# Weaving a pair's score parts among the units of the pair behind it, in the attention stage of a hybrid decoder block

## The chip, the cores and the metric

The kernel runs on one core of a Trainium2 chip, as one launch. The metric is the device time of that launch in microseconds (us). TensorE does the matrix products and transposes, VectorE (DVE) and ScalarE (ACT) the elementwise work and the reductions, GpSimd (POOL) some elementwise work beside them, and SyncE (SP) issues most of the DMAs. Each engine takes its instructions in the order in which the program wrote them, and waits on semaphores that the others count up.

## The reference

One decoder layer over 2048 positions of width 1024: an RMS norm, one wide projection, a convolution branch, a sparse attention branch, gates that merge the two, an output projection, and a SwiGLU feed-forward with its own norm. The part that matters here is the attention of eight heads of 64 over one shared key and value head. An indexer has chosen up to 256 keys for each query before:

```python
att = jnp.einsum('bqhd,bqkd->bhqk', qb, k_sel).astype(jnp.float32) * (HEAD_DIM ** -0.5)
dist = (t[None, :, None] - idx).astype(jnp.float32)
att = att - slopes[None, :, None, None] * dist[:, None]
att = jnp.where(valid, att, -jnp.inf)
p = jax.nn.softmax(att, axis=-1).astype(v.dtype)
return jnp.einsum('bhqk,bqkd->bqhd', p, v_sel)
```

The kernel gathers nothing. It computes the scores against all keys up to the query and adds a mask that holds the distance penalty and a very large value at every key that was not chosen.

## The kernel before

The sequence is cut into four groups `g` of 512 queries, each of four blocks of 128. A group goes through phase A (projections, convolution, indexer scores, choice of keys), phase C (attention, merge, output projection) and phase F (feed-forward). The change is in the attention loop of phase C, which every engine runs in its own order.

**Pairs.** The loop goes over 16 pairs of a query block and two heads, block by block: iteration `i` is block `i // 4` and heads `2 * (i % 4)` and the next one; `e` is 0 or 1 for the head in the pair. In iteration `i` the scores of pair `i` are made, and the pair `lag` iterations behind is finished. `lag` is 2 in groups 0 and 1, where four pairs' probabilities fit into their buffer, and 1 in groups 2 and 3, where two fit (`ways`, L241).

**Scores.** A block at place `b` in the sequence has `(b + 1) * 128` keys. A head's scores are made in parts of at most 1024 keys (`parts_of`, L267): one part in groups 0 and 1, two in groups 2 and 3. TensorE makes a part in one of two score buffers of PSUM (L1523 to L1528), two products for each 512 keys. VectorE adds the mask, scales, writes the result to the buffer of probabilities and reduces to the row's extreme (L1223); a head's second part takes the first one's extreme as its start and so waits for it. A score buffer is free again when VectorE has done that. Then ScalarE takes the exponential of the whole row in place, with its sum (L797).

**Units.** The finished probabilities are transposed in units of up to two tiles of 128 keys, for both heads at once (`slots`, L252). A pair with `n` tiles has 1, 1, 2, 2 units in group 0, then 3, 3, 4, 4, then 5, 5, 6, 6, then 7, 7, 8, 8 over the four blocks. A unit `k` goes through four steps: TensorE transposes it into one of two PSUM banks (L1482; it waits for both exponentials of its pair and for the low part of unit `k - 2`), ScalarE copies it out, rounded (L784), VectorE makes the low part, which is the rest (L1232), and TensorE multiplies the values by both parts (L1501, L1502), two units later in its own order. `slots` also cuts a pair's units in two halves, the first one the larger or equal.

**Finishing a pair.** VectorE takes the reciprocal of the pair's two sums (L1245). ScalarE spreads it over 64 columns for each head (`spread_sums`, L765, two activations at L771). TensorE spreads that over the partitions after the pair's last unit (L1506), ScalarE copies two pieces of the result out (`bc_copy`, L753, at L762 and L763, after the copy of the third unit behind the pair's last), and VectorE adds and scales into the attention output (`weigh`, L1179, at L1189 and L1191, after the low part of that same unit).

**Marks.** VectorE also turns the next block's choice of keys into a mask, in four steps to each 512 keys (`mark`, L936). In an iteration that does so, one step follows each of the first low parts, and what is left follows at the end. GpSimd completes the mask (L493, L497). In group `g` the first `g + 1` pairs of each of the first three blocks carry marks.

**The order within an iteration.** It is written by hand, and alike on the three engines. For each of the two heads: first the score parts of head `e` of pair `i`, all of them, then half `e` of the units of pair `i - lag`. On VectorE the reciprocal stands after the first half's units. On ScalarE the exponential of head `e` stands after the copies of half `e`, and the two spreads after the first copy of the second half. For a pair of eight units, on TensorE, with S for a score part, T for a unit's transposes and V for a unit's products with the values:

```
S00 S01 T0 V-2 T1 V-1 T2 V0 T3 V1 S10 S11 T4 V2 T5 V3 T6 V4 T7 V5
```

Of the kernel before, what the change touches and what calls it, by code (L numbers as in the profile page):

```python
# [23 lines left out]
def build_block(nc, A):  # L24
# [4 lines left out]
    P = 128  # L29
# [91 lines left out]
    with ctx:  # L121
# [141 lines left out]
        PAIRS = RT * HEADS // 2  # L263

# [24 lines left out]
        def place(k, end):  # L289

            return end % 4 if k % 4 == 2 and k >= end - 3 else k % 4
# [284 lines left out]
        def _(act):  # L576
# [49 lines left out]
            for ph, g in ORDER:  # L626
# [121 lines left out]
                elif ph == "C":  # L748
# [24 lines left out]

                    for i in range(PAIRS + lag):
                        for e in range(2):
                            banks = at[i - lag, e] if i >= lag else range(0)
                            for u, k in enumerate(banks):
                                w = table[k][2] * 2 * P
                                act.wait_ge(pt_psum, PT_BASE[g] + k + 1)
                                if k >= 4:  # L780

                                    moved = place(k, len(table)) != k % 4
                                    act.wait_ge(pt_used, PT_BASE[g] + (len(table) - 3 if moved else k - 3))
                                nc.scalar.activation(pt_hl(g, k, len(table), 0, w), PS[:, 4 + k % 2, 0:w], ACT.Copy).then_inc(pt_hi, 1)  # L784
                                bc_copy(k - 3)
                                if e == 1 and u == 0:
                                    spread_sums(PAIRS * g + i - lag)
                            if i >= lag and e == 1 and not banks:
                                spread_sums(PAIRS * g + i - lag)
                            if i < PAIRS:  # L790

                                n = (RT * g + i // (HEADS // 2) + 1) * P
                                act.wait_ge(s_masked, part(g, i, e, parts_of(g) - 1) + 1)
                                if e == 0 and i >= held:
                                    act.wait_ge(recip_done, PAIRS * g + i - held + 1)
                                row = prob(g, i, e)[:, 0:n]
                                nc.scalar.activation(row, row, ACT.Exp, bias=mx[:, i % held, e:e + 1], scale=-1.0,  # L797
                                                     accum_out=den[:, i % held, e:e + 1]).then_inc(exp_done, 1)
# [804 lines left out]
```

## Time and profile before

| | us |
|---|---|
| median of 3 runs | 3543.65 (3542.46 to 3550.31) |
| the profiled execution, its own time | 3540.12 |
| its span, first to last instruction | 3538.3 |
| TensorE busy | 3230.5 (91%) |
| VectorE busy | 2150.4 (61%) |
| ScalarE busy | 1187.3 (34%) |
| GpSimd busy | 710.5 (20%) |

The profile is that of one execution. Busy time is the sum over the whole span, in which stages of different kinds follow one another, so a stage's own limit has to be read from its own stretch. Matmuls are pipelined: a matmul of 512 columns is shown with some 390 ns, while the next one starts some 230 ns after it. PEclk is the share of TensorE's clock that was granted in a stretch; the mean over the span is 0.97. Starts and durations in a timeline are in us; instructions of one kind that follow each other directly are merged into one row with their count, and square brackets hold the idle time of the engine before the row and what ended it.

### The profile page before, as it was taken

Reading aid. Unit: us, or ns where it says so; the run is one execution under the profiler, and the core shown is the slowest. Engines: PE = TensorE matmul, PEld = TensorE weight load, DVE = VectorE, ACT = ScalarE, POOL = GpSimd, SP = SyncE. Lnnn points to the kernel's source line nnn. Section 1 sums busy time; section 2 is a strip of 40 time slices with the busy share of each in tenths; the row PEclk is TensorE's granted clock in tenths of the full one; section 3 lists DMA queues with packets and bytes.
Section 4 is the critical chain, followed back from the end, with each engine's and each line's share of the span. In section 5 each row is a group of like instructions: output and inputs, shape, how many; then the busy total and the mean of one; then the engine's idle time right before and its main releaser. Section 6 shows DMA issues by size and latency. Waiting matters only on the chain.

```text
span 3538.3 us, 41577 instructions
## 1 busy us (share of the span) xinstructions
PE 3230.5 (91%) x15045; PEld 2644.6 (75%) x15045; DVE 2150.4 (61%) x3645; ACT 1187.3 (34%) x2030; POOL 710.5 (20%) x482
## 2 busy tenths in 40 slices
PE   6991899999998899999998789999999877889998
PEld 5861688778887788768887678876888766768886
DVE  2758727598506827599954972759999888720001
ACT  3341541253334631261112653127111155521111
POOL 3420210035765000001212300000221231002212
PEclk9995999999998999999999999999999989999999
DMA  6970566579994365535554126552555500255554
GB/s 215 310 237 0 192 250 211 194 234 290 289 296 167 132 226 205 183 147 190 191 196 154 46 110 226 205 182 101 192 194 196 189 33 10 99 199 193 191 194 169
DMA packets 177565, 640.14 MB, mean 181 GB/s; under 512 B 11293, under 2 KB 95305, under 8 KB 115560
## 3 DMA queue, kind: packets, MB, share of 16 engines
q1 hardware_dynamic: 160512, 574.66, 47.1%
q10 hardware_dynamic: 16872, 63.01, 4.6%
q8 instruction: 121, 1.98, 0.2%
q14 instruction: 60, 0.49, 0.0%
HBM read 476.14 MB, written 161.48 MB: 180 GB/s over the span
## 4 chain that ended last, share of the span: by engine, by line
PE 63%; DVE 18%; issue 12%; ACT 4%; DMA 2%; POOL 0%; DVEq 0%; ACTq 0%; SPq 0%; POOLq 0%
PE PS L1363 14%; PE PS L1334 13%; PE PS L1336 13%; PE PS L1335 13%; DVE probs L1223 4%; DVE flags L1130 2%; DVE PT L1232 2%; DVE W L1232 1%; PE PS L1348 1%; PE PS L1349 1%; PE PS L1482 1%; PE PS L1350 1%; DVE W L1115 1%; DVE ties L956 1%; PE PS L1317 1%
## 5 line engine op out<-in xcount | busy, mean ns | idle before, releaser
L1130 DVE TENSOR_SCALAR_CACHE_REDUCE flags<-W,cand 128x1408 uint8<-128x1408 f32 (+3 forms) x462 | 683.5, 1479 | 53.8 <-DVE cand L1157 40.0
L1363 PE MATMUL PS<-WS,HT 128*128 128x512 f32 x2088 | 483.3, 391 | 5.2 <-POOL WS L443 3.0
L1363 PEld LDWEIGHTS PS<-WS,HT 128*128 128x128 f32 x2088 | 394.3, 189 | 88.2 <-issue 3.7
L1334 PE MATMUL PS<-HF,WS 128*128 128x512 f32 x1072 | 417.9, 390 | 4.5 <-DVE HF L930 2.6
L1335 PE MATMUL PS<-HF,WS 128*128 128x512 f32 x1072 | 417.5, 389 | 0.0
L1336 PE MATMUL PS<-HF,WS 128*128 128x512 f32 x1072 | 417.5, 389 | 0.0
L514 POOL TENSOR_TENSOR TMP<-TMP 128x512 f32<-128x512 f32 x88 | 113.2, 1287 | 1513.9 <-ACT TMP L866 1513.9
L443 POOL TENSOR_TENSOR WS<-RAW,WS 128x1024 fp32r<-128x1024 f32 x116 | 278.1, 2397 | 615.3 <-ACT WS L586 585.4
L1334 PE MATMUL PS<-HT,WS 128*128 128x512 f32 x824 | 325.4, 395 | 0.0
L1336 PE MATMUL PS<-HT,WS 128*128 128x512 f32 x824 | 321.2, 390 | 0.0
L1335 PE MATMUL PS<-HT,WS 128*128 128x512 f32 x824 | 321.0, 390 | 0.0
L1482 PE MATMUL PS<-ident,probs 128*128 128x128 f32 x1088 | 181.7, 291 | 100.4 <-DVE PT L1232 56.0
L1299 DVE TENSOR_TENSOR attn<-PS,XR 128x1024 f32<-128x1024 f32 x16 | 18.9, 1219 | 365.6 <-PE PS L1363 365.4
L1334 PEld LDWEIGHTS PS<-HF,WS 128*128 128x128 f32 x1072 | 201.4, 188 | 47.4 <-issue 3.1
L586 ACT ACTIVATE WS<-RAW 128x1024 fp32r<-128x1024 f32 x116 | 122.8, 1059 | 331.8 <-PE PS L1336 159.6
L1336 PEld LDWEIGHTS PS<-HF,WS 128*128 128x128 f32 x1072 | 201.4, 188 | 41.8
L1335 PEld LDWEIGHTS PS<-HF,WS 128*128 128x128 f32 x1072 | 201.4, 188 | 41.5
L1526 PE MATMUL PS<-KH,QS 128*128 128x512 f32 (+3 forms) x320 | 133.6, 417 | 106.8 <-DVE mx L1223 71.7
L1482 PEld LDWEIGHTS PS<-ident,probs 128*128 128x128 f32 x1088 | 129.7, 148 | 129.4 <-issue 107.1
L998 DVE SCALAR_TENSOR_TENSOR PS<-W,cw,PS 128x512 f32<-128x512 f32 x336 | 221.9, 742 | 0.2 <-issue 0.2
L1363 PE MATMUL PS<-W,HT 128*128 128x512 f32 x792 | 184.9, 389 | 0.0
L797 ACT ACTIVATE probs<-probs,mx 128x128 f32<-128x128 f32 (+15 forms) x128 | 153.3, 1198 | 85.5 <-DVE mx L1223 85.3
(218 smaller groups left out, 6039.9 us busy)
## 6 DMA issues: line engine op xcount, KB each, us to landing
WS<-split_weights_scratch SPq DMA_DIRECT2D x234, 1024.0 KB, 4.8
split_weights_scratch<-WS SPq DMA_DIRECT2D x116, 1024.0 KB, 5.0
W<-split_weights_scratch SPq DMA_DIRECT2D x114, 1024.0 KB, 4.8
RAW<-in_w_in SPq DMA_DIRECT2D x34, 512.0 KB, 6.0
RAW<-in_w_ffn_gate SPq DMA_DIRECT2D x22, 512.0 KB, 6.3
RAW<-in_w_ffn_up SPq DMA_DIRECT2D x22, 512.0 KB, 6.3
RAW<-in_w_ffn_down SPq DMA_DIRECT2D x22, 512.0 KB, 5.7
W<-in_x ACTq DMA_DIRECT2D x4, 2048.0 KB, 11.9
```

The source lines that it names most:

```text
L443: nc.gpsimd.tensor_tensor(out=WS[:, slot, 1, :], in0=RAW[:, slot, :], in1=WS[:, slot, 0, :].bitcast(f32), op=ALU.subtract).then_inc(w_lo, 1)
L586: nc.scalar.activation(WS[:, slot, 0, :], RAW[:, slot, :], ACT.Copy).then_inc(w_hi, 1)
L797: nc.scalar.activation(row, row, ACT.Exp, bias=mx[:, i % held, e:e + 1], scale=-1.0, accum_out=den[:, i % held, e:e + 1]).then_inc(exp_don ...
L998: nc.vector.scalar_tensor_tensor(out=TAPSUM[:, c, :], in0=GLU[:, c, ds(k0 + i, ROWS)], scalar=cw[:, c, ds(k0 + i, 1)], in1=TAPSUM[:, c, :] ...
L1130: step(nc.vector.tensor_scalar(flags[:, 0:n], SC[:, t, 0:n], cand[:, t:t + 1].bitcast(f32), 0.0, op, ALU.add, accum_out=count[:, t:t + 1]))
L1223: nc.vector.tensor_tensor_reduce(out=prob(g, i, e)[:, s:s + w], in0=score_bank(r)[:, 0:w], in1=M[:, b % RT % 2, s:s + w].bitcast(f32), sca ...
L1334: mm(PS[:, bank, :], wh, src[:, 0, k, :], start=k == 0, stop=False)
L1335: mm(PS[:, bank, :], wh, src[:, 1, k, :], start=False, stop=False)
L1336: ins = mm(PS[:, bank, :], wl, src[:, 0, k, :], start=False, stop=k == KD - 1)
L1363: ins = mm(PS[:, 2 * t + half, :], lhs, split(c, w_part)[:, half * 512:(half + 1) * 512], start=first and part == 0 and w_part == 0, stop= ...
L1482: ins = nc.tensor.transpose(PS[:, 4 + k % 2, (2 * a + e) * P:(2 * a + e + 1) * P], prob(g, i, e)[:, (k0 + a) * P:(k0 + a + 1) * P], ident[ ...
L1526: mm(o, lhs, KH[:, s:s + w], start=True, stop=False)
```

## The change

A new function `woven` gives each iteration one order for all three engines. All units of the older pair, both halves, are dealt out over the score parts of the two heads: after each part come some units, the last part is followed by three (or by all, if there are no more than three), and the rest is spread evenly over the parts before it. Score parts therefore stand apart with units between them where there are units enough. The iterations behind the last pair, which have no scores, take all units in one go.

On ScalarE, the exponential of a head comes right after the copy of the first unit behind the head's last part (at once, if no unit stands there), and the spreads come after all that belongs to the first head. On VectorE the reciprocal stands, as before, after what belongs to the first head, and TensorE follows the same order. Nothing is computed otherwise, and no buffer changes its size.

```diff
+        def woven(g, i, e, lag, at):
+
+            n = parts_of(g)
+            ks = range(at[i - lag, 0].start, at[i - lag, 1].stop) if i >= lag else range(0)
+            if i >= PAIRS:
+                return [(None, ks if e == 0 else range(0))]
+            rest = max(0, len(ks) - 3)
+            cut = [rest * v // (2 * n - 1) for v in range(2 * n)] + [len(ks)]
+            return [(v, ks[cut[n * e + v]:cut[n * e + v + 1]]) for v in range(n)]
...
                     for i in range(PAIRS + lag):
                         for e in range(2):
-                            banks = at[i - lag, e] if i >= lag else range(0)
-                            for u, k in enumerate(banks):
-                                w = table[k][2] * 2 * P
-                                act.wait_ge(pt_psum, PT_BASE[g] + k + 1)
-                                if k >= 4:
-
-                                    moved = place(k, len(table)) != k % 4
-                                    act.wait_ge(pt_used, PT_BASE[g] + (len(table) - 3 if moved else k - 3))
-                                nc.scalar.activation(pt_hl(g, k, len(table), 0, w), PS[:, 4 + k % 2, 0:w], ACT.Copy).then_inc(pt_hi, 1)
-                                bc_copy(k - 3)
-                                if e == 1 and u == 0:
-                                    spread_sums(PAIRS * g + i - lag)
-                            if i >= lag and e == 1 and not banks:
+                            for v, ks in woven(g, i, e, lag, at):
+                                exp_due = v is not None and v + 1 == parts_of(g)
+                                for k in ks:
+                                    w = table[k][2] * 2 * P
+                                    act.wait_ge(pt_psum, PT_BASE[g] + k + 1)
+                                    if k >= 4:
+
+                                        moved = place(k, len(table)) != k % 4
+                                        act.wait_ge(pt_used, PT_BASE[g] + (len(table) - 3 if moved else k - 3))
+                                    nc.scalar.activation(pt_hl(g, k, len(table), 0, w), PS[:, 4 + k % 2, 0:w], ACT.Copy).then_inc(pt_hi, 1)
+                                    bc_copy(k - 3)
+                                    if exp_due:
+                                        exponential(i, e)
+                                        exp_due = False
+                                if exp_due:
+                                    exponential(i, e)
+                            if i >= lag and e == 0:
                                 spread_sums(PAIRS * g + i - lag)
...
-                                for v in range(parts_of(g)):
+                            for v, ks in woven(g, i, e, lag, at):
+                                if v is not None:
                                     s, w = part_span(b, v)
...
-                            if i >= lag:
-                                for k in at[i - lag, e]:
+                                for k in ks:
...
-                                for v in range(parts_of(g)):
+                            for v, ks in woven(g, i, e, lag, at):
+                                if v is not None:
                                     r = part(g, i, e, v)
...
-                            if i >= lag:
-                                for k in at[i - lag, e]:
+                                for k in ks:
                                     transposes(k)
                                     values(k - 2)
```

`exponential(i, e)` is the exponential's old code, with its old waits, as a function. The two pieces after ScalarE's are VectorE's, the last two TensorE's.

## Rows read from the trace of the kernel before

**Rows 1.** Busy time in four stretches: us, PE, PEld, DVE, ACT, POOL, PEclk, DMA.

```profile
337.78:398.00 60.22, 46.05 (x252) 37.59 (x252) 48.33 (x156) 47.89 (x151) 6.70 (x8) 0.84 0.20 77
1099.60:1209.90 110.30, 90.05 (x577) 79.78 (x577) 102.69 (x210) 81.56 (x186) 33.84 (x27) 0.88 0.20 77
1916.00:2094.70 178.70, 136.44 (x897) 119.31 (x897) 153.00 (x322) 116.18 (x222) 39.78 (x33) 0.96 0.11 43
2830.00:3076.30 246.30, 193.33 (x1216) 171.24 (x1216) 199.41 (x368) 145.94 (x250) 43.80 (x37) 0.91 0.08 30
```

**Rows 2.** Chain of waits, 1170 to 1190 us (group 1), its shares by line.

```profile
by line: DVE probs L1223 43.7%; DVE PT L1232 21.0%; DVE W L1232 18.4%; DVE attn L1191 7.1%; issue 5.7%; DVE PS L1189 5.5%; DVE rs L1245 1.4%; DVE mx L1223 0.3%
```

**Rows 3.** Timeline of VectorE, group 1, one iteration: start, us, instruction.

```profile
1188.59 0.16 DVE L1245 RECIPROCAL rs<-den 128x2 f32<-128x2 f32 x1
1188.66 1.21 DVE L1223 CUSTOM_DVE_ANT_0 probs<-PS,QI 128x1024 f32<-128x1024 f32 x1
...
1189.79 0.69 DVE L1232 TENSOR_TENSOR W<-PS,W 128x512 fp32r<-128x512 f32 x1
1190.40 0.41 DVE L1189 TENSOR_TENSOR PS<-PS,attn 64x256 f32<-64x256 f32 x1
...
1191.48 0.69 DVE L1232 TENSOR_TENSOR W<-PS,W 128x512 fp32r<-128x512 f32 x1
...
1194.42 0.16 DVE L1245 RECIPROCAL rs<-den 128x2 f32<-128x2 f32 x1
```

**Rows 4.** Timeline of ScalarE, group 1, the same iteration.

```profile
1188.98 0.60 ACT L784 ACTIVATE W<-PS 128x512 fp32r<-128x512 f32 x1
1189.60 0.38 ACT L762 ACTIVATE attn<-PS 64x256 f32<-64x256 f32 x1
1189.99 0.28 ACT L763 ACTIVATE attn<-PS 128x128 f32<-128x128 f32 x1
1190.17 0.58 ACT L771 ACTIVATE attn<-ones,rs 128x64 f32<-128x64 f32 x2
1190.64 0.59 ACT L784 ACTIVATE W<-PS 128x512 fp32r<-128x512 f32 x1
1191.12 1.15 ACT L797 ACTIVATE probs<-probs,mx 128x1024 f32<-128x1024 f32 x1
...
1192.25 1.32 ACT L784 ACTIVATE PT<-PS 128x512 fp32r<-128x512 f32 x2
```

**Rows 5.** Timeline of VectorE, group 0, from one reciprocal to the next.

```profile
385.24 0.17 DVE L1245 RECIPROCAL rs<-den 128x2 f32<-128x2 f32 x1
385.32 0.67 DVE L1223 CUSTOM_DVE_ANT_0 probs<-PS,QI 128x512 f32<-128x512 f32 x1
...
389.14 0.17 DVE L1245 RECIPROCAL rs<-den 128x2 f32<-128x2 f32 x1
```

**Rows 6.** Groups of instructions by form: ScalarE's exponentials; busy us, mean ns of one.

```profile
L797 ACT ACTIVATE probs<-probs,mx 128x2048 f32<-128x2048 f32 x8 | 16.0, 2003 | 0.0
...
L797 ACT ACTIVATE probs<-probs,mx 128x768 f32<-128x768 f32 x8 | 7.5, 933 | 5.1 <-DVE mx L1223 5.1
```

**Rows 7.** Timeline of VectorE, group 2, two reciprocals in a row, 12 tiles.

```profile
2056.44 0.17 DVE L1245 RECIPROCAL rs<-den 128x2 f32<-128x2 f32 x1
...
2067.53 0.17 DVE L1245 RECIPROCAL rs<-den 128x2 f32<-128x2 f32 x1
```

**Rows 8.** Timeline of VectorE, group 3, two reciprocals in a row, 16 tiles.

```profile
3044.02 0.15 DVE L1245 RECIPROCAL rs<-den 128x2 f32<-128x2 f32 x1
...
3057.68 0.15 DVE L1245 RECIPROCAL rs<-den 128x2 f32<-128x2 f32 x1
```

**Rows 9.** Timeline of TensorE, group 3: transposes before and after an idle stretch.

```profile
2985.01 0.63 PE L1482 MATMUL PS<-ident,probs 128*128 128x128 f32 x4 [0.57 <-DVE W L1232]
...
2988.78 1.09 PE L1482 MATMUL PS<-ident,probs 128*128 128x128 f32 x4 [2.66 <-DVE PT L1232]
```

More of the change, by code:

```diff
@@ L772, in spread_sums, with exponential @@
                                                  scale=rs[:, n % 2, f:f + 1]).then_inc(rsb_ready, 1)
+                    def exponential(i, e):
+                        n = (RT * g + i // (HEADS // 2) + 1) * P
+                        act.wait_ge(s_masked, part(g, i, e, parts_of(g) - 1) + 1)
+                        if e == 0 and i >= held:
+                            act.wait_ge(recip_done, PAIRS * g + i - held + 1)
+                        row = prob(g, i, e)[:, 0:n]
+                        nc.scalar.activation(row, row, ACT.Exp, bias=mx[:, i % held, e:e + 1], scale=-1.0,
+                                             accum_out=den[:, i % held, e:e + 1]).then_inc(exp_done, 1)
@@ L788, in _ @@
-                            if i >= lag and e == 1 and not banks:
-                                spread_sums(PAIRS * g + i - lag)
[L790 to L798, printed above, removed]
+                            for v, ks in woven(g, i, e, lag, at):
[13 more added lines that the diff above has]
+                                    exponential(i, e)
@@ L1237, in _ @@
                                     weigh(k - 3)
+                            if i >= lag:
                                 if e == 0:
```

## The prediction

> **What bounds the kernel now.** I read the stretches of the four attention stages first, one per group of 512 queries [rows 1]; the change touches nothing outside them. They last 60, 110, 179 and 246 us, 595 of the 3538 us span. VectorE is the busiest engine in all four: it works 102.7 of 110.3 us in group 1, but leaves 25.7 us idle in group 2 and 46.9 in group 3. So group 1 has nothing to win, and groups 2 and 3 have 72.6 us that a better order could win at most. Next the chain of waits in a steady stretch of group 1 [rows 2]: every step on it with a name is VectorE's, so ScalarE and TensorE are hidden there. Then the queues of VectorE and ScalarE through one iteration there [rows 3, 4]: one pair from reciprocal to reciprocal takes 5.83 us, and the work in it fills it.
>
> I use letters. R0, R1: VectorE's masked reduction of a head's scores (L1223). E0, E1: its exponential (L797). C and L: ScalarE's copy (L784) and VectorE's low part (L1232) of one unit of the older pair. W: the weighing of a finished pair (L1189 to L1191), which waits for B, two copies (L762, L763). D: reciprocal (L1245); X: the two spreads (L771), which wait for D.
>
> From start to start [rows 3, 4]: R of 1024 columns 1.13, its result at 1.21; L 0.60; W 1.08; D 0.07; on ScalarE C 0.62 (0.48 when an exponential follows), B 0.57, X 0.47, E of 1024 columns 1.13. VectorE's sum in group 1 is 2 x 1.13 + 4 x 0.60 + 1.08 + 0.07 = 5.81 of the 5.83. This order works because each exponential has other units' copies ahead of it in ScalarE's queue, done before VectorE asks for them.
>
> **The change, part by part.** No instruction is added or dropped, no DMA is moved, and SP's and POOL's queues keep their order (POOL's mask work waits for the last mark, which still has the rest of the iteration behind it); I cost those at nothing. What moves is where scores and exponentials stand.
>
> *Group 1* has one score part per head, so the cut gives zero or one unit between the two parts and three behind the second. For four units ScalarE's queue becomes C0, E0, X, C1, E1, C2, B, C3, and VectorE's R0, L0, D, R1, L1, L2, W, L3. Now C1 stands behind E0 and X, and C2 behind E1, and VectorE has only 0.60 of L1 to do while E1 and C2 run. X is a new wait at this place, with all the second head's copies queued behind it; here D is done before E0 ends (1.13 + 0.60 + 0.07 + 0.16 against 1.21 + 1.13), so X costs its 0.47 and no wait. The path through one iteration: R0 1.21, E0 1.13, X 0.47, C1 0.48, E1 1.13, C2 0.62, B 0.57, W 1.08, L3 0.60, sum 7.29, and about 0.03 at each of five changes of engine: 7.4 instead of 5.83, so +1.6. Six iterations have four units; four of them have narrower rows or a one-tile last unit, so I take 1.5: +9 us. The eight iterations with three units have no unit before E0: VectorE needs L0, which waits for R0, E0, X and C0. At 768 columns E is 0.93 [rows 6] and R about 0.87 (scaled from 1024): 0.94 + 0.92 + 0.47 + 0.60 = 2.93, against R0 + D + R1 = 1.81 of own work: 1.1 idle. Then L1 waits for C1 behind E1: 0.48 + 0.92 + 0.60 = 2.0 from C0's start, 0.8 beyond L0, and about 0.4 where a mark fills it (half of them). That is 1.5 to 1.9 each, mean 1.7, less some 0.1 idle now: +13. Group 1: **+22** (bounds +15, if ScalarE's copies start earlier than I have them, and +27).
>
> *Group 0* now turns in 3.90 us [rows 5]. For two units ScalarE's queue becomes E0, X, C0, B, E1, C1. Path: R0 0.67 [rows 5], E0 0.70 (0.72 by the scale of rows 4 and 6), X 0.47, C0 0.62, B 0.57, E1 0.70, C1 0.60, L1 0.60: 4.93, with changes of engine 5.0, +1.1. Two iterations have these sizes, four are narrower (+0.7), and the eight with one unit take 0.2 longer each by the same path: **+7** (bounds +3 and +10).
>
> *Group 2*, two parts per head. The chance is real here: parts stand apart, so the second reduction no longer follows the first directly. Six units at 12 tiles: ScalarE C0, C1, E0, X, C2, B, C3, E1, C4, C5; VectorE R00, L0, R01, L1, D, R10, L2, W, R11, L3, L4, L5. E of 1536 columns is 1.57 (between 1.15 and 2.00 [rows 4, 6]). Path: R00 1.13, L0 0.60, R01 0.75, E0 1.55, X 0.47, C2 0.60, L2 0.69, W 1.08, R11 0.75, E1 1.55, C4 0.60, L4 0.60, L5 0.60: 10.97, with 0.2 of changes 11.2. Now: 11.09 [rows 7]. So the hole moves (from behind the two reductions to behind E1) and does not close. I take **+1** for the stage (bounds -7 and +8, half a us a pair).
>
> *Group 3*, eight units at 16 tiles: here two units follow the first head's second part, so C2 stands behind E0, and X, which needs D, waits until W is over, with C3 queued behind it. Path: R00 1.13, L0 0.60, R01 1.21, E0 1.98, C2 0.60, L2 0.69, W 1.08, D 0.17 to its result, X 0.47, C3 0.60, L3 and L4 1.20, R11 1.21, E1 1.98, C6 0.60, L6 and L7 1.20: 14.72, with changes 14.9 instead of 13.66 [rows 8]: +1.25 for each of four pairs, +5. In the other twelve iterations VectorE also marks keys for the next block, and these marks stand in the holes; I take no change there, between -0.7 and +0.7 each. Group 3: **+5** (bounds -4 and +14).
>
> TensorE's place: its idle time before a transpose in group 3 reaches 2.66 us, and the four transposes behind it took 1.09 us instead of 0.63, at the lower of the clock's two levels, 1.2 instead of 2.4 GHz [rows 9]. In my walk those gaps become several of 1 to 1.6 us. I take no clock gain in groups 2 and 3, and no loss in groups 0 and 1, where the transposes have slack. The Trainium skill (TensorE: Matmul & The Clock Gate, section HAM oscillation — how this bites in real kernels) says that repeated idle gaps drop the array to half rate and that every restart pays anew; by that rule the shorter gaps would give back about 0.5 us in each of some ten pairs of group 3, and the sum would be 5 lower.
>
> The tail of each stage: the last pair's spread now follows all its units, under 0.2 us each: nothing.
>
> **The sum.** 22 + 7 + 1 + 5 = +35. The profiled execution took 3540.1 us, so 3575; it stands 3.5 below the median of the three runs, 3543.65, so on their scale **3578**.
>
> **The rivals.**
> *Faster.* If ScalarE runs so far ahead that the exponentials' place doesn't matter, the spread parts only help: VectorE no longer waits behind two reductions, and half of the 72.6 us in groups 2 and 3 [rows 1] goes, with group 1 unharmed: -36, 3508. For it: ScalarE is busy only 59 to 65% there. Against it: an exponential cannot start before its reduction ends, and the copy behind it in the queue can't pass it. It decides by whether C2 starts before E0 ends. Chance 0.10.
> *No change to tell.* A gain of 25 in groups 2 and 3 (the marking pairs lose their long gaps, and the clock stays high) pays for groups 0 and 1: 3544, give or take 7, which is the 0.2% that a measurement of this kernel can tell. Chance 0.10.
> *Slower still.* In groups 0 and 1 TensorE now waits more and shows a mean clock of 0.84 and 0.88 already [rows 1]. If it stays low there, each unit's transposes come 0.46 later, which counts in the eight three-unit iterations and, with later low parts, in half the others: about +8 to +15 more, 3590. Chance 0.13.
> *The weave hardly happens.* In groups 0 and 1 it can't, with one part a head: that is in my forecast, not beside it.
>
> **How the numbers follow.** My forecast, +15 to +50, has 0.67. Faster 0.10 and same 0.10 as above; the rest, 0.80, is slower. The bounds of the four terms added as independent give about +-16; that is 3562 to 3594. I reach to 3556 below (groups 0, 1 and 3 all at their lower bounds would be 20 less, 3558) and to 3598 above, which takes in most of the clock rival.
>
> **What would show it.** Right: group 1's stage near 132 us with VectorE's busy time still 103, its idle time now ended by ScalarE's copies (L1232 waiting for L784), and 7.2 to 7.5 us from reciprocal to reciprocal at four units; group 0 near 67; group 3's last pairs near 14.9. Wrong: group 1 at 110, or waits of L1232 no longer than now, or reciprocals in group 2 and 3 under 10 and 12.5 us apart at full width.

## The result, and the profile after

| | before | after |
|---|---|---|
| median, us | 3544.99 (3542.46 to 3550.31, 4 runs) | 3583.19 (3581.68 to 3584.03, 4 runs) |
| ratio, 95% interval | 1 | 1.0105 (1.0093 to 1.0117) |
| span of the profiled execution | 3538.3 | 3581.4 |
| stage of group 0, 1, 2, 3 | 60.3, 108.8, 177.6, 244.3 | 71.9, 131.3, 178.0, 246.4 |

The change makes the kernel 38.2 us slower by the medians, 1.05%. A stage is counted here from the start of its first reduction to the end of the last product that spreads a reciprocal, a us or two tighter than the stretches of [rows 1] in groups 1 to 3. The four stages differ by +11.6, +22.4, +0.5 and +2.0 us, together +36.5. The spans of the profiled executions lie 43.1 apart; the other 6.6 lie between the stages and, 3.2 of them, behind the last one. In kernels whose code for a stage is that of before, group 0 took 60.3 to 61.8, group 1 108.8 to 110.2, so some 1.5 us of a stage is chance. In groups 2 and 3, kernels with the same code differ by up to 2.8 us (before and e2 below, after and e1, c2 and c4), so their +0.5 and +2.0 can't be told from no change.

In the changed kernel the reduction R is L1239, the exponential E L791, the copy C L805, the low part L L1247, the weighing W L1204 and L1206, its two copies B L772 and L773, the reciprocal D L1261, the spreads X L781, the transposes L1498. First the four stages by windows (answers to rows 1):

```profile
338.04:409.97 71.93, 47.00 (x252) 38.64 (x252) 48.72 (x155) 47.06 (x150) 7.03 (x8) 0.80 0.17 68
1113.48:1244.73 131.25, 93.22 (x572) 82.28 (x571) 101.91 (x208) 79.76 (x185) 31.36 (x23) 0.88 0.15 60
1953.08:2131.11 178.03, 136.76 (x891) 117.66 (x890) 151.15 (x319) 113.71 (x221) 38.66 (x33) 0.95 0.11 42
2870.12:3116.49 246.37, 187.21 (x1212) 160.74 (x1210) 197.14 (x366) 144.90 (x249) 41.83 (x32) 0.95 0.07 27
```

VectorE and ScalarE are busy for about as long as in [rows 1]; group 1 is 22 us longer with VectorE's 102 us unchanged. All that was added is idle time. The chain of waits in a steady stretch of group 1, 1206 to 1226 us (answers to rows 2), by line:

```profile
by line: issue 33.6%; ACT probs L791 20.7%; DVE W L1247 17.4%; ACT W L805 7.4%; DVE PS L1204 6.5%; DVE probs L1239 6.1%; DVE attn L1206 5.5%; ACT attn L781 4.8%; DVE mx L1239 1.1%; ACT PT L805 1.0%; ACTq L804 0.4%; ACTq L771 0.2%
```

In [rows 2] every named step was VectorE's. Now ScalarE's exponential (20.7%), copies (8.4% in two groups) and spreads (4.8%) are on it. The reductions' fall from 43.7% to 6.1% says less: a third of this chain is "issue", time for which the view names no cause, and one such piece runs from 1216.28 to 1217.36, while a first reduction was running. The timeline of VectorE through the iteration with four units that answers to [rows 3]:

```profile
1217.96 0.15 DVE L1261 RECIPROCAL rs<-den 128x2 f32<-128x2 f32 x1
1218.04 1.20 DVE L1239 CUSTOM_DVE_ANT_0 probs<-PS,QI 128x1024 f32<-128x1024 f32 x1
...
1219.72 0.69 DVE L1247 TENSOR_TENSOR PT<-PS,PT 128x512 fp32r<-128x512 f32 x1 [0.47 <-ACT PT L805]
1221.33 0.69 DVE L1247 TENSOR_TENSOR W<-PS,W 128x512 fp32r<-128x512 f32 x1 [0.92 <-ACT W L805]
1222.03 0.42 DVE L1204 TENSOR_TENSOR PS<-PS,attn 64x256 f32<-64x256 f32 x1
...
1225.46 0.15 DVE L1261 RECIPROCAL rs<-den 128x2 f32<-128x2 f32 x1
```

And of ScalarE through the same iteration (answers to rows 4):

```profile
1217.48 1.15 ACT L791 ACTIVATE probs<-probs,mx 128x1024 f32<-128x1024 f32 x1 [1.27 <-DVE mx L1239]
1218.54 0.19 ACT L791 ACTIVATION_READ_ACCUMULATOR probs<-probs,mx 128x1 f32 x1
1218.63 0.57 ACT L781 ACTIVATE attn<-ones,rs 128x64 f32<-128x64 f32 x2
1219.11 0.57 ACT L805 ACTIVATE PT<-PS 128x512 fp32r<-128x512 f32 x1
1219.59 1.14 ACT L791 ACTIVATE probs<-probs,mx 128x1024 f32<-128x1024 f32 x1
1220.63 0.19 ACT L791 ACTIVATION_READ_ACCUMULATOR probs<-probs,mx 128x1 f32 x1
1220.72 0.58 ACT L805 ACTIVATE W<-PS 128x512 fp32r<-128x512 f32 x1
```

And TensorE's transposes of the unit that the last of these copies takes:

```profile
1218.19 0.63 PE L1498 MATMUL PS<-ident,probs 128*128 128x128 f32 x4 [0.33 <-DVE PT L1247]
```

The reader is to put the three side by side. The copy at 1219.11 stands behind an exponential and the spreads; VectorE's low part of it waits 0.47. The copy at 1220.72 has had its transposes since 1218.82 and follows the second exponential with no idle time before it: only its place in the queue held it back, and its low part waits 0.92. From reciprocal to reciprocal it is 7.50 us, against 5.83 in [rows 3]. The Trainium skill (PSUM — Partial Sum Buffer, section Engine vs sequencer instructions) says that the queues of ScalarE and VectorE are strictly first in, first out; these rows agree.

The view that tells most is VectorE's groups of instructions, with the idle time ahead of each and what ended it (busy us, mean ns, then idle us by releaser). Low parts in group 1, before and then after:

```profile
L1232 DVE TENSOR_TENSOR PT<-PS,PT 128x512 fp32r<-128x512 f32 (+1 forms) x29 | 18.6, 667 | 2.7 <-ACT PT L784 2.7
L1232 DVE TENSOR_TENSOR W<-PS,W 128x512 fp32r<-128x512 f32 (+1 forms) x27 | 16.9, 628 | 1.3 <-ACT W L784 1.0
```

```profile
L1247 DVE TENSOR_TENSOR PT<-PS,PT 128x512 fp32r<-128x512 f32 (+1 forms) x29 | 19.2, 669 | 13.6 <-ACT PT L805 13.4
L1247 DVE TENSOR_TENSOR W<-PS,W 128x512 fp32r<-128x512 f32 (+1 forms) x27 | 17.0, 630 | 11.7 <-ACT W L805 11.4
```

From 4.0 to 25.3: these 21.3 us are nearly all of the stage's 22.4. The waits of the reductions rise from 3.9 to 5.0. Now low parts and reductions in group 3, where the stage hardly changed; before, then after:

```profile
L1232 DVE TENSOR_TENSOR PT<-PS,PT 128x512 fp32r<-128x512 f32 (+1 forms) x61 | 40.3, 676 | 8.1 <-ACT PT L784 7.6
L1223 DVE CUSTOM_DVE_ANT_0 probs<-PS,QI 128x1024 f32<-128x1024 f32 x32 | 38.9, 1216 | 19.0 <-PE PS L1527 19.0
L1232 DVE TENSOR_TENSOR W<-PS,W 128x512 fp32r<-128x512 f32 (+1 forms) x59 | 38.7, 659 | 16.1 <-ACT W L784 15.8
L1223 DVE CUSTOM_DVE_ANT_0 probs<-PS,QI,first_top 128x640 f32<-128x640 f32 (+3 forms) x32 | 34.7, 1084 | 4.7 <-PE PS L1527 0.2
```

```profile
L1247 DVE TENSOR_TENSOR PT<-PS,PT 128x512 fp32r<-128x512 f32 (+1 forms) x61 | 41.2, 678 | 11.7 <-ACT PT L805 11.6
L1239 DVE CUSTOM_DVE_ANT_0 probs<-PS,QI 128x1024 f32<-128x1024 f32 x32 | 38.7, 1210 | 6.2 <-PE PS L1544 6.2
L1247 DVE TENSOR_TENSOR W<-PS,W 128x512 fp32r<-128x512 f32 (+1 forms) x59 | 38.3, 661 | 32.8 <-ACT W L805 32.5
L1239 DVE CUSTOM_DVE_ANT_0 probs<-PS,QI,first_top 128x640 f32<-128x640 f32 (+3 forms) x32 | 34.5, 1077 | 0.5
```

An unchanged stage hides two large changes here. The waits for scores fall from 23.7 to 6.7 us: score parts that stand early among the units do what the diff suggests. The waits of low parts for copies rise from 24.2 to 44.5. Group 2 has the same, smaller: 10.0 to 5.2, and 13.9 to 19.5.

### The profile page after: what moved, and what is told of

Its sections match the earlier page's. It is cut to its first block, busy times and chain, and to the rows that moved or that the text cites. A ratio compares the mean times of both kernels' runs of the same rounds, so it can differ in the third digit from the quotient of the medians.

```text
span 3581.4 us, 41577 instructions
## 1 busy us (share of the span) xinstructions
PE 3237.2 (90%) x15045; PEld 2641.2 (74%) x15045; DVE 2149.0 (60%) x3645; ACT 1186.2 (33%) x2030; POOL 708.4 (20%) x482
## 4 chain that ended last, share of the span: by engine, by line
PE 61%; DVE 17%; issue 14%; ACT 5%; DMA 2%; POOL 1%; DVEq 0%; ACTq 0%; SPq 0%; POOLq 0%
PE PS L1379 14%; PE PS L1350 13%; PE PS L1351 13%; PE PS L1352 13%; DVE probs L1239 3%; DVE flags L1145 2%; DVE W L1247 1%; DVE W L1130 1%; PE PS L1364 1%; PE PS L1365 1%; PE PS L1366 1%; DVE PT L1247 1%; DVE ties L971 1%; PE PS L1333 1%; PE PS L1498 1%
## 5 line engine op out<-in xcount | busy, mean ns | idle before, releaser
L1498 PE MATMUL PS<-ident,probs 128*128 128x128 f32 x1088 | 182.6, 291 | 128.7 <-DVE W L1247 63.4
L1498 PEld LDWEIGHTS PS<-ident,probs 128*128 128x128 f32 x1088 | 131.2, 149 | 168.4 <-issue 157.5
L791 ACT ACTIVATE probs<-probs,mx 128x128 f32<-128x128 f32 (+15 forms) x128 | 153.7, 1201 | 185.2 <-DVE mx L1239 184.9
```

The source lines that it names most:

```text
L1498: ins = nc.tensor.transpose(PS[:, 4 + k % 2, (2 * a + e) * P:(2 * a + e + 1) * P], prob(g, i, e)[:, (k0 + a) * P:(k0 + a + 1) * P], ident[ ...
```

## The experiments

All figures of the table are of one kind with those above: the stages from the profiled execution, the ratio against the kernel before as it ran on the same chip. The last two columns are VectorE's idle time ahead of low parts and ahead of reductions, the sums of rows like those just shown.

| run | median, us | ratio, interval | stages of groups 0 to 3 | group 1: low parts, reductions | group 3: low parts, reductions |
|---|---|---|---|---|---|
| before | | | 60.3, 108.8, 177.6, 244.3 | 4.0, 3.9 | 24.2, 23.7 |
| after | 3583.19 | 1.0105 | 71.9, 131.3, 178.0, 246.4 | 25.3, 5.0 | 44.5, 6.7 |
| e1_late_groups | 3552.63 | 1.0019 (1.0009 to 1.0028) | 61.7, 110.1, 180.0, 247.1 | 4.4, 4.5 | 44.6, 7.4 |
| e2_early_groups | 3580.34 | 1.0095 (1.0078 to 1.0112) | 71.9, 131.3, 178.4, 246.1 | 25.2, 4.9 | 24.4, 25.0 |
| e3_exp_alone | 3618.06 | 1.0202 (1.0182 to 1.0221) | 60.3, 119.5, 203.3, 281.2 | 15.5, 3.8 | 60.7, 22.5 |
| e4_weave_late_exp | 3576.67 | 1.0087 (1.0070 to 1.0104) | 71.8, 123.7, 180.1, 244.5 | 18.6, 5.0 | 30.0, 18.2 |
| e5_spread_old | 3570.62 | 1.0065 (1.0050 to 1.0081) | 66.6, 128.7, 176.5, 245.5 | 25.0, 3.9 | 42.5, 9.2 |
| e6_exp0_behind_copy | 3546.70 | 0.9998 (0.9988 to 1.0007) | 56.5, 115.5, 173.6, 243.8 | 11.3, 4.1 | 42.4, 7.9 |
| c1_weigh_early | 3539.30 | 0.9981 (0.9972 to 0.9990) | 60.3, 108.9, 174.5, 241.9 | 4.0, 3.9 | 21.5, 23.2 |
| c3_split_only | 3531.42 | 0.9954 (0.9941 to 0.9968) | 61.8, 110.2, 180.7, 226.4 | 4.2, 4.6 | 14.6, 17.3 |
| c2_split_second | 3513.42 | 0.9913 (0.9899 to 0.9926) | 60.4, 110.1, 173.0, 220.8 | 4.2, 4.7 | 11.5, 13.6 |
| c4_with_group0 | 3510.12 | 0.9896 (0.9879 to 0.9912) | 57.0, 108.8, 170.2, 223.5 | 4.4, 3.6 | 12.7, 14.8 |
| c5_split_both | 3525.13 | 0.9937 (0.9920 to 0.9954) | 54.9, 110.2, 177.2, 230.6 | 4.5, 5.0 | 24.3, 11.2 |

The runs beginning with e take the change apart; those beginning with c look for a version that keeps what it won in groups 2 and 3. All of them compute everything; only orders differ. Their code is shown in short form: lines that do nothing in a run are left out, and a cut is marked by three dots.

**In which groups the cost lies.** The weave in groups 2 and 3 alone, and in groups 0 and 1 alone. In `woven`, and with the old places of exponentials and spreads where it doesn't weave (the second kernel has `g < 2`):

```diff
+            if g >= 2:
+                ...
+            half = at[i - lag, e] if i >= lag else range(0)
+            if i >= PAIRS:
+                return [(None, half)]
+            return [(v, range(0)) for v in range(n - 1)] + [(n - 1, half)]
```

> The change in groups 2 and 3 alone; groups 0 and 1 keep the order of the kernel before. Main theory (the loss is ScalarE's exponential in front of a copy that VectorE needs, and it is large only in groups 0 and 1): the stages of groups 0 and 1 last 60 and 109 us as before, those of groups 2 and 3 178 and 246 as in the changed kernel, and the time is 3545 to 3551 us. Rival (something outside those two stages costs the time, or the loss of a group comes back later): above 3565.

> The change in groups 0 and 1 alone. Main theory: the two stages last 72 and 131 us as in the changed kernel, groups 2 and 3 as before, the time 3577 to 3585 us. Rival (the loss is shared by all four groups): under 3570.

The early groups alone cost 0.95% of the change's 1.05%, with the same stages as in the change; the late groups alone cost 0.19%, a little more than expected. So groups 0 and 1 carry the loss.

**The exponentials alone.** The old order, and only the exponential put behind the first copy that follows its head's last score part:

```diff
                                     bc_copy(k - 3)
...
+                                    if exp_due:
+                                        exponential(i, e)
+                                        exp_due = False
```

> Score parts, units and spreads stand as in the kernel before; only the exponentials move, to right behind the first copy that follows the head's last part. Main theory (the exponential's place alone is the cost): in group 1 the path of a four-unit iteration is R0 1.21, E0 1.13, C1 0.60, L1 0.60, D 0.07, R1 1.21, E1 1.13, C3 0.60, L3 0.60, 7.2 to 7.3 us instead of 5.83 at full width, so the stage loses some 15 to 22 us with no weaving at all, and the time is 3562 to 3580. Rival (where units and score parts stand is the cost): group 1 within 3 us of before and the time 3545 to 3550.

Group 1 lost 10.7 us where 15 to 22 were expected, and its last full iteration took 7.31 us, as the queue's path said. Group 0 lost nothing: a half has one unit there, so the exponential stood behind the first copy already. What was not expected is groups 2 and 3: +25.8 and +36.9. In two rows of group 3, ScalarE's exponential and then VectorE's low part:

```profile
3110.31 2.00 ACT L797 ACTIVATE probs<-probs,mx 128x2048 f32<-128x2048 f32 x1 [0.85 <-DVE mx L1253]
...
3112.31 0.58 ACT L812 ACTIVATE PT<-PS 128x512 fp32r<-128x512 f32 x1
```

```profile
3110.19 0.69 DVE L1261 TENSOR_TENSOR PT<-PS,PT 128x512 fp32r<-128x512 f32 x1
3112.92 0.69 DVE L1261 TENSOR_TENSOR PT<-PS,PT 128x512 fp32r<-128x512 f32 x1 [2.04 <-ACT PT L812]
```

The second copy of a half stands behind 2 us of exponential, and VectorE waits 2.04 for it, once a head. Low parts wait 60.7 us in group 3 instead of 24.2, and the reductions gain nothing (22.5 for 23.7). So with the old order of units and parts this place of the exponential costs in groups 1 to 3, most in the late ones where it is longest. Under the weave it does not cost that: the change itself takes 178.0 and 246.4 us there.

**The weave alone.** The change, with each exponential behind all copies of its part:

```diff
-                                    if exp_due:
-                                        exponential(i, e)
-                                        exp_due = False
                                 if exp_due:
                                     exponential(i, e)
```

> Score parts and units woven as in the change, but each exponential stands behind all copies that follow its head's last part, so E1 ends the iteration. Main theory: in group 1 E1 is off the path; R0 1.21, E0 1.13, X 0.47, C1 0.60, L1, L2 and L3 1.80, W 1.08 remain, 6.3 to 6.5 us at full width (before 5.83, changed 7.50), the stage lasts 119 to 124 us, and the time is 3560 to 3572. Rival (the weave is the cost): group 1 at 131 us and the time within 4 us of the changed kernel.

Group 1 came out near what was expected, 123.7 us and 6.52 in the last full iteration: of the 22.4 us there, 7.6 are the second exponential's place. The total missed, because group 0 kept its whole loss, 71.8: with one or two units behind the last part and none behind the first, this edit moves the first head's exponential not at all. In group 3 low parts now wait 30.0 instead of 44.5, but the reductions 18.2 instead of 6.7: one hole is traded for the other, and the stage, 244.5, is within chance of the change's 246.4.

**The spreads.** The change, with X back behind the first copy of the second head:

```diff
                                     bc_copy(k - 3)
+                                    if e == 1 and first and i >= lag:
+                                        spread_sums(PAIRS * g + i - lag)
+                                        first = False
...
-                            if i >= lag and e == 0:
+                            if i >= lag and e == 1 and first:
                                 spread_sums(PAIRS * g + i - lag)
```

> The changed kernel with one thing put back: the two spreads X stand after the first copy of the second head's units again, so that copy no longer waits behind them and their reciprocal. Main theory (exponentials in front of copies): X stays on the path, only one copy later, so group 1 stays at 129 to 132 us and the time within 4 us of the changed kernel, 3579 to 3587. Rival (the spreads' new place, with every copy of the second head queued behind their wait, is what costs): group 1 under 122 us and the time under 3570.

12.6 us come back, more than the 4 that the main theory allowed, and group 1 does not fall under the 122 us that the rival asked for: neither had the sizes right. In the stages 5.4 come back in group 0, which is nearly half of that group's loss, and 2.6 in group 1. In group 0 it is 0.38 for each of the fourteen iterations that have units, near to the 0.47 that X takes [rows 4].

**The first exponential.** Units among the score parts as in the change, but in groups 0 and 1 the first head's exponential is held back until the first copy of the second head is out, X comes behind it, and the second exponential at the end:

```diff
                                     bc_copy(k - 3)
+                                    if held_back:
+                                        exponential(i, 0)
+                                        held_back = False
...
                                 if exp_due:
-                                    exponential(i, e)
+                                    if g < 2 and e == 0:
+                                        held_back = True
+                                    else:
+                                        exponential(i, e)
```

(and ahead of the last line the one held back, if no copy came; the exponential right behind the first copy only in groups 2 and 3; X as in the run before.)

> The change, but in groups 0 and 1 the first head's exponential is held back until the first copy of the second head is out, with the spreads behind it, and the second head's exponential stands at the end of its iteration; the units keep the places among the score parts that the change gave them, and groups 2 and 3 weave as in the change, with the spreads at their old place. Main theory (it is the place of the exponentials and the spreads ahead of copies that costs in groups 0 and 1, not the cut of the units, 0 or 1 behind the first head's scores and 3 behind the second's): group 0's stage 60 to 64 us, group 1's 109 to 114, a four-unit iteration of group 1 near 5.9 and a three-unit one near 5.3, the time 3545 to 3556. Rival (the cut itself costs, since with no unit behind the first reduction there is nothing to cover the first exponential): group 1's stage above 120 us, the time above 3565.

The main theory holds, and the rival falls: with the units cut as in the change, group 1 takes 115.5 us instead of 131.3 and group 0 even 56.5, less than before. The sizes for group 1 were too low: four-unit iterations take 5.38 to 6.78, 6.25 on average (expected 5.9), three-unit ones without marks up to 5.74 (5.3). Its rows in a four-unit iteration of group 1, VectorE:

```profile
1198.18 0.69 DVE L1269 TENSOR_TENSOR PT<-PS,PT 128x512 fp32r<-128x512 f32 x1
1199.74 0.69 DVE L1269 TENSOR_TENSOR W<-PS,W 128x512 fp32r<-128x512 f32 x1 [0.86 <-ACT W L812]
```

One copy still stands behind the first exponential and X, 0.86. So of group 1's 22.4 us, 15.8 are the places of the exponentials and the spreads in ScalarE's queue. The other 6.6 were not taken apart: the units are still cut as in the change, but that one copy also still stands behind an exponential, and the low parts wait 11.3 us here against 4.0 before.

**Keeping the gain of groups 2 and 3.** Those groups' gain was in the waits for scores, and it needs no exponential moved. In groups 2 and 3, first the weighing and its copies one unit earlier, the two loops behind the last pair likewise, and the order as before:

```diff
-                                    bc_copy(k - 3)
+                                    bc_copy(k - (2 if g >= 2 else 3))
...
-                                    weigh(k - 3)
+                                    weigh(k - (2 if g >= 2 else 3))
```

> The order of the kernel before, with the weighing W and its copies B one unit earlier (behind the second unit that follows the pair's last) in groups 2 and 3. Main theory (late groups lose to VectorE's holes of 0.6 to 0.9 us in which it waits for a copy behind a bank's round trip): W, 1.08 us, fills the first hole, group 3's full-width iterations take 13.0 to 13.2 us instead of 13.67, group 2's 10.4 to 10.6 instead of 11.09, and the time falls by 5 to 10 us, 3535 to 3540. Rival (the marking iterations give it back, or the earlier wait of B holds ScalarE): within 3 us of before.

The time, 3539.30, lies where the main theory had it; iterations at full width took 12.7 to 13.0 us in group 3 and 9.9 to 10.5 in group 2, a little less than said.

Then with it, one unit of the second half between the second head's two score parts, with the exponentials behind all copies (c2), and that unit alone, with the weighing where it was (c3); in the last line of the branch for the old order, above:

```diff
-            return [(v, range(0)) for v in range(n - 1)] + [(n - 1, half)]
+            u = 1 if n == 2 and e == 1 else 0
+            return [(v, range(0)) for v in range(n - 2)] + ([(n - 2, half[:u])] if n > 1 else []) + [(n - 1, half[u:])]
```

> As the run before it, and besides one unit between the two score parts of the second head in groups 2 and 3; the first head's parts stay together, in the shadow of the other pair's second exponential, and exponentials stay behind all copies. Main theory: the bank's round trip of the second half runs beside the second reduction, so the full-width iterations take 12.2 to 12.8 us in group 3 and 9.5 to 10.2 in group 2, and the time is 3522 to 3536 us, below both kernels. Rival (any unit between parts costs what the change lost): at or above 3545.

> The kernel before, but in groups 2 and 3 one unit of the older pair's second half stands between the two score parts of the second head; the exponentials keep their place behind all copies of their half and the weighing keeps its place, one unit later than in the run before it that combined both edits. Main theory (the second reduction no longer follows the first directly and the score buffer comes free earlier; that alone carries the gain of the combined run): group 3's stage 222 to 230 us, group 2's 173 to 178, the time 3516 to 3528. Rival (the unit between the parts only pays once the weighing is out of its way): group 3's stage above 235 us, the time 3532 or more.

The early weighing alone gives 0.19%, the unit between the parts alone 0.46%, both together 0.87%: more than their sum, by 0.22 points where the three intervals leave about 0.2 open. The combined run came out below its range of 3522 to 3536. Its full-width iterations took 12.7 to 12.9 us in group 3 and 9.0 to 9.6 in group 2, about as said, but 20.5 of the 23.5 us gained in group 3 came in the twelve iterations ahead of those, all of which mark keys as well. c3's group 3 is as its main theory had it (226.4), its group 2 is not (180.7 where 173 to 178 were expected), and the time lies between the two theories. Group 3 in the combined run:

```profile
L1261 DVE TENSOR_TENSOR PT<-PS,PT 128x512 fp32r<-128x512 f32 (+1 forms) x61 | 41.0, 678 | 6.9 <-ACT PT L812 6.6
L1253 DVE CUSTOM_DVE_ANT_0 probs<-PS,QI 128x1024 f32<-128x1024 f32 x32 | 38.9, 1217 | 11.1 <-PE PS L1558 11.0
L1261 DVE TENSOR_TENSOR W<-PS,W 128x512 fp32r<-128x512 f32 (+1 forms) x59 | 38.5, 659 | 4.6 <-ACT W L812 4.2
L1253 DVE CUSTOM_DVE_ANT_0 probs<-PS,QI,first_top 128x640 f32<-128x640 f32 (+3 forms) x32 | 34.6, 1080 | 2.5
```

Both kinds of wait fall together, 24.2 to 11.5 and 23.7 to 13.6; the change had bought the second with the first. Of the 23.5 us gained in this stage these are 22.8.

**The best order of each group, and one part more.** The combined run with e6's order in group 0 (`if g == 0` in `woven`), and the same with a unit between the first head's parts too:

```diff
-            u = 1 if n == 2 and e == 1 else 0
+            u = 1 if n == 2 else 0
```

> The combined run (old order, in groups 2 and 3 the weighing one unit earlier and one unit between the second head's two score parts), and in group 0 the order of the run that held the first head's exponential back until the first copy of the second head was out. Main theory (stages are independent, so gains add): group 0's stage 56 to 57 us, the other three as in the combined run, 110, 173 and 221, the time 3506 to 3512. Rival (group 0's gain is given back by what follows it, which doesn't start earlier): the time 3513 or more, with group 0's stage still near 57.

> The run sent beside this one, with one unit of the older pair's first half between the two score parts of the first head too. Main theory (what paid between the second head's parts, a second reduction that doesn't wait for the first one's result and for its score buffer, pays between the first head's as well, if less, since VectorE's remaining idle time in group 3, 22 us, is near to what the exponentials leave uncovered): group 3's stage 216 to 221 us, group 2's 170 to 174, the time 3498 to 3511. Rival (the first exponential now comes one unit later, so the transposes behind both exponentials do too): group 3's stage 224 us or more, the time above 3514.

c4 is the fastest kernel of the study, 1.04% under the kernel before and 2% under the changed one by the medians; group 0's gain shows in the stage as expected (57.0), while its difference from c2 in the time, 3.3 us, is within what the two intervals leave open. In c5 the rival was right: 15 us are lost against c4. Rows of its group 3, a transpose on TensorE between two rows of VectorE:

```profile
3020.46 1.22 DVE L1261 CUSTOM_DVE_ANT_0 probs<-PS,QI 128x1024 f32<-128x1024 f32 x1 [0.17 <-PE PS L1566]
3021.60 0.66 PE L1520 MATMUL PS<-ident,probs 128*128 128x128 f32 x4 [1.29 <-ACT probs L797]
...
3022.92 0.69 DVE L1269 TENSOR_TENSOR PT<-PS,PT 128x512 fp32r<-128x512 f32 x1 [1.23 <-ACT PT L812]
```

The first unit of a pair can't be transposed before the pair's second exponential is done, and that one is the last in the iteration before. In c4, where the first head's two reductions stand in a row, VectorE has no idle time before this low part (3007.29); here one reduction stands before it, and 1.23 us are left bare. Not every such order gains: this unit has nothing ahead of it.

## Why the prediction was right, and where it was off

**Group 1, +22: measured +22.4**, by the path that was walked: low parts waiting for copies behind exponentials, VectorE's busy time unchanged, 7.50 us a pair where 7.4 was said. Its parts were less exact and made up for each other, which is luck: 11.3 against 9 in the iterations with four units, 11.1 against 13 in those with three. Of the six four-unit iterations five lost 1.65 to 1.71 each (said: 1.5), and the last one 2.95 with the stage's tail. Of the eight three-unit ones the four without marks lost 1.36 to 2.46 (said: 1.5 to 1.9); of the four that mark keys two lost 1.46 and 1.69, and two nothing, -0.02 and -0.14. The hole was there in these two as well: VectorE's idle time rose by 1.1 and 1.5. What made up for it is that the mark steps themselves took less time, 6.2 us instead of 7.4 and 2.7 instead of 4.4. The first step of the second one, before and then after:

```profile
1131.74 2.22 DVE L954 TENSOR_SCALAR ties<-W,cand 128x384 f16<-128x384 f32 x1
```

```profile
1149.85 0.41 DVE L969 TENSOR_SCALAR ties<-W,cand 128x384 f16<-128x384 f32 x1
```

Before, GpSimd was still busy with the output rows of group 0 while this step ran; after, it had finished them at 1145.76. That the one slowed the other was not tried.

**Group 0, +7: measured +11.6**, above its bound of 10. The step that failed is "the eight with one unit take 0.2 longer each by the same path". They took 0.65 on average, 5.2 together, and the six with two units 6.4 where 5 was said. In two of the eight, 1.46 and 1.38 were lost. VectorE in one of them: before, the low part follows the first head's reduction; after, it follows the second head's.

```profile
347.65 0.42 DVE L1223 CUSTOM_DVE_ANT_0 probs<-PS,QI 128x256 f32<-128x256 f32 x1
...
347.99 0.42 DVE L1232 TENSOR_TENSOR WS<-PS,WS 128x256 fp32r<-128x256 f32 x1
```

```profile
349.36 0.40 DVE L1239 CUSTOM_DVE_ANT_0 probs<-PS,QI 128x256 f32<-128x256 f32 x1
...
350.78 0.42 DVE L1247 TENSOR_TENSOR WS<-PS,WS 128x256 fp32r<-128x256 f32 x1 [1.01 <-ACT WS L805]
```

Before, the marks of the iteration ahead gave the copy its time, since nothing of the new pair stood before it in ScalarE's queue. After, the copy waits for this pair's first exponential and X wherever the marks stand. A walk through a steady iteration can't show that; the first iteration behind the marks has to be walked by itself.

**Group 2, +1: measured +0.5. Group 3, +5: measured +2.0.** In group 3 the four iterations at full width lost 1.43 to 1.66 each, 6.4 together (said: 5); VectorE's reciprocals there, and two in a row in group 2 (answers to rows 8 and 7):

```profile
3066.12 0.17 DVE L1261 RECIPROCAL rs<-den 128x2 f32<-128x2 f32 x1
...
3081.22 0.17 DVE L1261 RECIPROCAL rs<-den 128x2 f32<-128x2 f32 x1
```

```profile
2103.01 0.15 DVE L1261 RECIPROCAL rs<-den 128x2 f32<-128x2 f32 x1
...
2114.06 0.16 DVE L1261 RECIPROCAL rs<-den 128x2 f32<-128x2 f32 x1
```

15.10 us where 14.9 was said against 13.66 now [rows 8], and 11.05 where 11.2 was said. The twelve others of group 3 gained 4.3 together, inside the bounds (eight either way), though single ones ran from -1.6 to +0.5, outside the 0.7 of the walk. "The hole moves and does not close" is what the waits show: 21.8 us gained ahead of reductions in groups 2 and 3, 25.9 lost ahead of low parts.

**The spreads** were priced at 0.47 on the path and no wait: putting them back gave 0.38 an iteration in group 0 (e5), near that price, and 0.18 in group 1, under half of it; e5 moves them one copy further and does not take them away, so this is not a price by itself.

**The sum**, +35, against +36.5 in the stages and +38.2 between the medians; 3583.19 lies within the range. Group 0 came out 4.6 above its term and group 3 3.0 below, so part of that agreement is luck. What the missing 1.7 is was not tried. The four bounds "added as independent" give 13 to 15, not the 16 of the prediction; the stated range is wider than either.

**The rivals.** *Faster* named its own test, whether the copy starts before the exponential ends: it doesn't. In the rows of group 1 above, C1 starts at 1219.11, 0.48 us after E0 has ended, and C2 at 1220.72, as E1 ends. Its gain on the reductions was real, but it took the copies' delay for nothing. *No change* asked for some 25 us in groups 2 and 3: 21.8 were there, ahead of the reductions, and were spent ahead of the low parts of the same groups. *Slower still* by the clock did not come: group 1 shows 0.88 as before, group 0 0.80 for 0.84, and kernels with group 0's old code took 60.3 to 61.8 us at clocks from 0.79 to 0.89, so the clock is not what cost that group its 11.6.

**The clock in group 3.** The granted clock rose there from 0.91 to 0.95, but the transposes got no cheaper: of some 110 sets of four, 7 ran over 0.9 us before and 9 after, so the 5 us by the rule of the Trainium skill that the prediction names did not come that way. The prediction's choice, no gain from it, stands. In c2 the stage shows a clock of 0.98, and 2 such sets.

## What to carry to other kernels

Where an engine takes its instructions in order, the price of moving one is paid by what now stands behind it: walk the queue from the long instruction to the first short one that another engine is waiting for, and keep that short one ahead. Read an unchanged stage by its waits, each with its releaser, before and after: a gain and a loss of 20 us each can cancel, and then they can often be had apart, as here by a unit between two score parts without moving the exponentials. Put such a unit only where its own input is already done.

## What the runs showed of the hardware

An idle stretch's length by itself did not tell how fast TensorE restarted. Sets of four transposes behind idle stretches in group 3, before and then after:

```profile
2956.85 0.63 PE L1482 MATMUL PS<-ident,probs 128*128 128x128 f32 x4 [2.67 <-DVE PT L1232]
2972.28 1.09 PE L1482 MATMUL PS<-ident,probs 128*128 128x128 f32 x4 [2.67 <-DVE PT L1232]
```

```profile
2991.36 1.09 PE L1498 MATMUL PS<-ident,probs 128*128 128x128 f32 x4 [1.22 <-DVE PT L1247]
3005.45 0.63 PE L1498 MATMUL PS<-ident,probs 128*128 128x128 f32 x4 [1.92 <-DVE W L1247]
```

After 2.67 us of idling the transposes ran once at 2.4 GHz (0.63) and once at 1.2 GHz (1.09); after 1.22 us they ran slow, after 1.92 fast. Over the stage, fewer long gaps did go with a higher clock: ten gaps over 1.5 us ahead of such sets and a clock of 0.91 before, six and 0.95 after, three and 0.98 in c2. The granted clock of the single stretches agrees with the rows: 0.51 from 2971.5 to 2975.0 before, 1.00 from 3005.0 to 3008.0 after. The Trainium skill (TensorE: Matmul & The Clock Gate, section HAM oscillation — how this bites in real kernels) says that each idle gap past a limit makes the array start again slowly; the stage means go the same way, but the single rows above show no such limit: the array ran slow after 1.22 us and at full rate after 2.67, and there the measurement decides.
